# One bias in eight moved from VectorE to TensorE in the differential attention of a two-layer encoder

### Which function is being tuned?

```python
def diff_attention(q, k, v, pos, slopes, lam):
    ...
    def one(args):
        qi, pi = args
        sc = jnp.einsum('bhcqe,bhcke->bhcqk', qi, k).astype(jnp.float32) * scale
        dist = jnp.abs(pi[:, :, None] - pos[:, None, :]).astype(jnp.float32)
        sc = sc - slopes[None, :, None, None, None] * dist[:, None, None]
        a = jax.nn.softmax(sc, axis=-1)
        return jnp.einsum('bhqk,bhkv->bhqv', a[:, :, 0] - lam * a[:, :, 1], vf)
```

### What does the change do?

In all accumulators of a layer but the first, the step with `kt` 5, the sixth, is taken off VectorE: 15 of 256 steps in each layer, 30 in all. TensorE adds its bias with two diagonal products. For that pair it claims the second PSUM slot ahead of the first step's scores and issues the diagonal products of both steps, then the scores of both. ScalarE then waits for the scores of that step themselves.

```diff
 def on_dve(i):
 
-    return i >= C0 and (i - C0) % 2 == 1
+    return i >= C0 and (i - C0) % 2 == 1 and not (i > C0 + 16 and (i - C0) % 16 == 5)
...
                 for mp in range(2):
                     e.matmul(t.SL[s][:, mp * 512:(mp + 1) * 512], t.diagC[:, u * 128:(u + 1) * 128], t.dist[:, kt, :],
                              start=True, stop=False)
-                scores(i, s, False)
-                s = slot(("sc", l, i + 1), (st["s"] + 1) % 3)
-                scores(i + 1, s, True)
+                if on_dve(i + 1):
+                    scores(i, s, False)
+                    s = slot(("sc", l, i + 1), (st["s"] + 1) % 3)
+                    scores(i + 1, s, True)
+                else:
+
+                    s2 = slot(("sc", l, i + 1), (st["s"] + 1) % 3)
+                    for mp in range(2):
+                        e.matmul(t.SL[s2][:, mp * 512:(mp + 1) * 512], t.diagC[:, u * 128:(u + 1) * 128],
+                                 t.dist[:, kt + 1, :], start=True, stop=False)
+                    scores(i, s, False)
+                    scores(i + 1, s2, False)
                 st["s"] += 2
```

### What does the profiler show before the change?

How to read it: one execution, slowest core, us unless ns; L and a number is a source line. 1 busy time by engine, 2 the same in 40 slices (tenths; PEclk the granted TensorE clock), 3 DMA queues, 4 the chain that set the end, 5 groups by cost and what they waited for, 6 DMA issues and landing times.

```text
span 3701.1 us, 46387 instructions; the slowest of 8 cores (3695.7 to 3701.1 us)
## 1 busy us (share of the span) xinstructions
PE 3536.0 (96%) x16888; PEld 1522.9 (41%) x16888; DVE 1569.6 (42%) x1857; ACT 1608.2 (43%) x1722; POOL 262.9 (7%) x324
## 2 busy tenths in 40 slices
PE   6999999999989999999999999999998999999998
PEld 3444444434423334444434444443353333444444
DVE  4443437551467753121231212575306777412114
ACT  4100127986578862101121011489937888210012
POOL 0000011000100000000000000200001000010000
PEclk8999999999989999999999999999998999999999
DMA  6344342011222301343224413500122223033334
GB/s 135 63 62 60 61 47 12 18 27 29 70 54 72 63 16 23 36 44 39 24 36 47 45 23 35 43 13 16 35 58 66 51 50 61 4 38 34 43 40 109
DMA packets 309147, 166.83 MB, mean 45 GB/s; under 512 B 177536, under 2 KB 290688, under 8 KB 308608
## 3 DMA queue, kind: packets, MB, share of 16 engines
q0 software_dynamic: 238048, 108.15, 23.4%
q1 hardware_dynamic: 70880, 55.73, 5.4%
HBM read 227.60 MB, written 18.15 MB: 66 GB/s over the span
## 4 chain that ended last, share of the span: by engine, by line
PE 83%; DVE 5%; ACT 4%; issue 4%; DMA 3%; SPq 0%; POOL 0%; ACTq 0%; DVEq 0%; POOLq 0%
PE ps L710 33%; PE ps L731 16%; PE ps L878 6%; PE ps L899 5%; PE ps L747 4%; PE ps L1043 4%; PE ps L1067 3%; PE ps L1009 2%; PE ps L1019 2%; ACT arena L1297 2%; PE ps L921 2%; DVE ps L1745 1%; DVE arena L1461 1%; ACT arena L1250 1%; PE ps L800 1%
## 5 line engine op out<-in xcount | busy, mean ns | idle before, releaser
L710 PE MATMUL ps<-arena 128*128 128x512 bf16 x5632 | 1240.0, 382 | 26.8 <-DVE arena L1461 26.8
L710 PEld LDWEIGHTS ps<-arena 128*128 128x128 bf16 x5632 | 549.3, 98 | 716.1 <-issue 63.1
L1174 ACT ACTIVATE arena<-ps 128x1024 f32<-128x1024 f32 x176 | 180.1, 1023 | 1335.1 <-PE ps L710 1335.1
L731 PE MATMUL ps<-arena 128*128 128x512 bf16 x2816 | 615.9, 379 | 0.0
L1489 DVE TENSOR_TENSOR arena<-arena,ps 128x1024 bf16<-128x1024 f32 x176 | 214.5, 1220 | 841.7 <-PE ps L710 841.5
L1297 ACT ACTIVATE arena<-ps 128x1024 bf16<-128x1024 f32 x528 | 509.7, 1022 | 88.1 <-DVE ps L1745 57.9
L1250 ACT ACTIVATE arena<-ps 128x1024 bf16<-128x1024 f32 x512 | 496.7, 1021 | 48.4 <-PE ps L878 44.8
L731 PEld LDWEIGHTS ps<-arena 128*128 128x128 bf16 x2816 | 275.6, 98 | 332.2
L1745 DVE SCALAR_TENSOR_TENSOR ps<-arena,ps 128x1024 f32<-128x1024 f16 x256 | 313.8, 1227 | 138.9 <-PE ps L1009 137.2
L1503 DVE SCALAR_TENSOR_TENSOR arena<-ps,arena 128x1024 f32<-128x1024 f32 x128 | 156.7, 1224 | 467.9 <-PE ps L731 467.9
L878 PE MATMUL ps<-arena 96*128 96x512 bf16 x1024 | 303.8, 378 | 6.1 <-ACT arena L1250 1.8
(11 more groups left out here) (139 smaller groups left out, 2359.7 us busy)
## 6 DMA issues: line engine op xcount, KB each, us to landing
arena<-ffn_w_gate POOLq DMA_DIRECT2D x44, 512.0 KB, 8.5
arena<-ffn_w_up POOLq DMA_DIRECT2D x44, 512.0 KB, 11.4
arena<-i_dist POOLq DMA_DIRECT2D x34, 512.0 KB, 4.8
arena<-i_den SPq DMA_DIRECT2D x64, 256.0 KB, 3.5
arena<-ffn_w_down POOLq DMA_DIRECT2D x32, 384.0 KB, 7.3
arena<-ffn_w_down POOLq DMA_DIRECT2D x32, 320.0 KB, 6.1
i_dist<-arena SPq DMA_DIRECT2D x68, 128.0 KB, 1.7
arena<-x SPq DMA_DIRECT2D x16, 512.0 KB, 17.5
```

The lines of the kernel that those rows point to most:

```text
L710: ins = e.matmul(t.SL[s][:, n * 512:(n + 1) * 512], t.wgu[b][:, g_, c, j * 128:(j + 1) * 128], t.hT[:, c, tq * 512:(tq + 1) * 512], start= ...
L731: ins = e.matmul(t.SL[s][:, n * 512:(n + 1) * 512], t.wd[b][:, fcl, :], t.aT[:, fcl, th * 1024 + n * 512:th * 1024 + (n + 1) * 512], start ...
```

### What were the times without the change?

| what | value |
|---|---|
| time, median of 3 runs | 3708.27 us |
| the profiled execution: its time, its span | 3702.9 us, 3701.1 us |
| TensorE busy | 3536.0 us (96% of the span) |
| VectorE busy | 1569.6 us (42%) |
| ScalarE busy | 1608.2 us (43%) |
| group C of the first layer, 1049 to 1350 us: TensorE, VectorE, ScalarE busy | 279.27, 221.45, 256.52 us of 301 |
| granted TensorE clock there | 0.98 |

### What happened to the run time?

Change in run time: -0.36%.

The changed kernel took 3694.02 us, the median of 6 runs, against 3709.19 us for 6 runs of the kernel before. The ratio is 0.9964, with a 95% interval of 0.9948 to 0.998, so about 13 us were saved (0.36% of 3709). All ratios here leave out runs in which one die ran at a lower clock; where a median in a table would say something else, the ratio is the figure to take.

The account below looks back on a forecast made before the run. In group C TensorE and ScalarE were taken as nearly balanced, the end set by whichever was held up last. Saving 1.1 us and paying 0.43 us, 0.7 us net for each of 30 accumulators, 20 us, gave 3687 us, range 3668 to 3706.

Parts of the forecast that it names:

- The direction: Whole kernel: faster, by 20 us to 3687 us; chance 0.98 of staying within 2%.
- the mechanism: Group C hand-overs: VectorE's copy and normalization delay the bias of kt 5, stalling ScalarE 1.43 us, then TensorE 0.69 us.
- the sum: Group C, each of 30 accumulators: 1.1 us saved and 0.43 us paid, 0.7 us net, 20 us in all.
- The relief: ScalarE at kt 5: most of the 1.43 us stall goes, some 0.3 us stays, about 1.1 us saved per accumulator.
- The cost: TensorE, pair with kt 5: two added diagonal products lie on the path, 0.43 us each time, 13 us in all.
- The way to the other side: Group C: TensorE is the real limit, the stall only filled slack, 13 us added: 3721 us; no separate chance given.

### Why was the prediction right, and which terms were off?

**The cause.** Once per accumulator, at the hand-over where VectorE copies the finished one out of PSUM, its queue held that copy (1.29 us) and a piece of normalization (0.75 us) ahead of the bias of kt 5, the sixth of the 16 steps of the next accumulator, and ScalarE, and behind it TensorE, waited for that bias. The change takes away exactly that bias. With it left out on both engines the kernel took 21 us less (ratio 0.9943); the same change made at kt 13, where nothing like the copy stands ahead of the bias, cost 17 us (1.0046). So the place of the bias makes the gain, not the 30 times 1.23 us of VectorE work.

**The direction and the mechanism were right, the sum only in part.** The prediction forecast about 20 us saved, 0.7 us for each of 30 accumulators; 13 us came (0.9964, interval 0.9948 to 0.998), or 0.43 us for each. Both terms of the sum were too large, and as one is a gain and the other a cost, the errors partly cancelled; that much of the agreement is luck.

**The relief was over-sized: 1.1 us expected for each accumulator, 0.70 us measured** (with the bias left out on both engines). The expectation took a stall of 1.43 us from one hand-over and let 0.3 us stay. In the profiled execution of the kernel before, ScalarE's idle time just ahead of kt 5 is 1.43 us at most, and that in 104 of 240 hand-overs (15 accumulators, two layers, eight cores); in most of the others it is about 1.05 us, in 15 it is 0.39 us, and the mean is 1.18 us. And more than 0.3 us stays: with the bias left out on both engines ScalarE's mean idle time ahead of kt 7 is 0.54 us, where it was 0.04 us; in the changed kernel it is 0.56 us. Over a whole accumulator its idle time fell from 1.87 to 1.19 us with the bias left out, by 0.68 us, which is about the relief. Late reciprocals, for which VectorE waits on a DMA (1.03 us in one case), play little part: ScalarE's mean idle time ahead of kt 3 went from 0.21 to 0.27 us.

**The cost was over-sized: 0.43 us expected to lie on the path, about 0.27 us measured** (0.70 less 0.43 us in the intervals between hand-overs; 21 less 13 us in the times, whose intervals overlap a little). The prediction missed two things that work against each other. TensorE also waits for the PSUM slot that the products go into, 0.31 us at one hand-over of the changed kernel. But the products stand in a pair in which TensorE waited already, for VectorE to copy the finished accumulator out of the slot that the next value products need. That wait is 9.8 us over the program with the bias left out on both engines and 3.0 us in the changed kernel, and the pair takes 2.56 and 2.83 us, 0.27 us more (means of the eight cores). So about half of what the products and the slot wait take was idle time. TensorE's waits for ScalarE ahead of a pair's first products fell from 21.2 us to 5.4 us with the products and to 5.5 us without them: taking the bias off VectorE removes those, and the products don't run in them. With the change made at kt 13, where no copy is waited for, the cost is 0.57 us for each pair. Putting the first step's scores ahead of the slot's claim removed the slot wait and left the time as it was (0.9964 again), but that order lengthens the pair by 0.21 us of its own, so what the slot wait alone costs stays open.

**The way to the other side** was that TensorE is the real limit and the whole 13 us are added. With the products added and VectorE's bias kept the kernel was only 3 us slower (1.0008, interval 0.9999 to 1.0018): as long as the stall is there, the products fit into it and into the wait for the copy. At kt 13, with neither of these waits to fill, that bad case did come about, 17 us slower (10 to 24 us by the interval).

**The share of busy time would have misled.** TensorE was busy for 96% of the span, VectorE for 42%, and moving work from the second to the first made the kernel faster. The Trainium skill says in "Perfetto Trace Analysis", section Identifying the Most-Contended Engine, that TensorE's matmul busy share is no good measure of how near it is to its limit, and in section Optimization Strategy that one should look for the gaps on the engine that limits a stretch and for what they wait on; the trace agrees, with 0.69 us of TensorE's waiting behind a late bias in a stretch where its slices look full.

### What carries over to other kernels?

Before moving work between engines, find the one place where an in-order queue holds a needed operation behind other work, and move that operation; the same move at a quiet place cost 17 us here. Size a repeated stall from all of its occurrences, not from the clearest one, and ask what the waiting engine will wait for next. Look as well for waits in the stretch that takes the work: the same products cost 8 us in a pair that already waited for a copy, and 17 us in one that didn't. Gain and cost of such a move don't add: the cost was 3 us while the stall was there and 8 us once it was gone.

### What did the runs show of the hardware?

A full product of 128 rows and 512 columns adds about 0.215 us in the chain (0.43 us for two), while its row in the page shows a mean of 386 ns. In the chain of the kernel before, 690 matmuls of this size in a row, in a half-step, took 150.73 us, 0.218 us each, at a granted clock of 0.99. The Trainium skill's "TensorE: Matmul & The Clock Gate", section Back-to-back issue gap, gives about 216 ns for an isolated one, with which both agree, and 131 ns for a sustained stream of weight loads and matmuls, with which they do not; the measurement decides.

Four score matmuls with 32 contraction rows, on two row groups, took 0.54 us in a row, less than four full products would (4 times 0.215 us). Split into two pairs with full products between them, scores and products together took 1.18 us in place of 1.06 us, and the whole pair of steps took 2.58 us, 0.21 us more than one without these products and the two products (1.94 and 0.43 us). The Trainium skill's "TensorEngine Tiling (Array Packing)", section Key Properties, says that a change of tiling mode drains the engine; the extra time for the split points the same way.
